# Attention's P and outputs transposed by DMA in a decoder layer on eight cores, with both key heads' value products in one step

### What does this kernel compute?

```python
def decoder_layer(x, ...):
    x = x + 0.5 * rms_norm(swiglu_ffn(rms_norm(x, ffn1_norm_pre), ffn1_w_up, ffn1_w_down), ffn1_norm_post)
    m, nk, nv, nc, ns = parallel_mixers(rms_norm(x, mix_norm_pre), w_in, attn_sinks, ...)
    x = x + rms_norm(m, mix_norm_post)
    x = x + 0.5 * rms_norm(swiglu_ffn(rms_norm(x, ffn2_norm_pre), ffn2_w_up, ffn2_w_down), ffn2_norm_post)

def sink_attend(q, k, v, mask, sinks):      # 8 query heads, 2 key heads, head size 64
    s = jnp.einsum('...qkgd,...skd->...kgqs', q, k) * (A_HEAD_DIM ** -0.5)
    s = jnp.where(mask, s, -jnp.inf)
    m = jnp.maximum(jnp.max(s, axis=-1, keepdims=True), sink)
    e = jnp.exp(s - m)
    p = e / (jnp.sum(e, axis=-1, keepdims=True) + jnp.exp(sink - m))
    return jnp.einsum('...kgqs,...skd->...qkgd', p.astype(v.dtype), v)

def parallel_mixers(h, ...):
    qa, ka, va, qkvb, zb, ab, bb, ga, gb = split_columns(h @ w_in)
    oa, new_k, new_v = swa_prompt(qa, ka, va, attn_sinks)            # branch A
    ob, new_s = gated_delta_chunked(q, k, v, g, beta, s0)            # branch B, chunks of 64
    merged = jax.nn.sigmoid(ga) * (oa @ w_branch_a) + jax.nn.sigmoid(gb) * (ob @ w_branch_b)
    return merged @ w_out, ...
```

### What does the change do?

For tiles 0 to 15, SyncE transposes `P` into `PT` with a DMA transpose once the exponentials of a key head are done, and `Obf` into `oast` with another, whose end it waits for before it issues the store. TensorE's transposes of both and the copies out of PSUM are gone for these tiles. Steps `b0`, `c0`, `b1`, `c1` and `od` become one step `cc`, in which the value products of both key heads go to banks 2 and 3, one reciprocal and one multiplication follow. Scores of the second key head now wait for the first head's exponentials, and the next tile's scores for `Obf`. The exponentials wait for the DMA that read the last tile's `P`. The fractions in `AT` and `PROJECT_SHIFT` are others. The sample tile (16) keeps its steps.

```diff
-ATT = ['a0', 'b0', 'c0', 'a1', 'b1', 'c1', 'od']
+ATT = ['a0', 'a1', 'cc']
+ATT_S = ['a0', 'a1', 'b0', 'b1', 'c0', 'c1']
 AT = {
-    'scan': {'sx': 0.115, 's1': 0.249, 's2': 0.402, 'sv': 0.524, 'sk': 0.600, 'so': 0.864, 'sn': 1.003},
-    'prep': {'dec': -0.008, 'kkt': 0.045, 'ntr': 0.194, 'l1': 0.293, 'l2': 0.405, 'l3': 0.503, 'l4': 0.626, 'l5': 0.645, 'yl': 0.818},
-    'attention': {'a0': 0.021, 'b0': 0.241, 'c0': 0.380, 'a1': 0.497, 'b1': 0.626, 'c1': 0.740, 'od': 0.929},
+    'scan': {'sx': 0.096, 's1': 0.249, 's2': 0.402, 'sv': 0.518, 'sk': 0.600, 'so': 0.874, 'sn': 1.003},
+    'prep': {'dec': -0.008, 'kkt': 0.058, 'ntr': 0.175, 'l1': 0.364, 'l2': 0.412, 'l3': 0.543, 'l4': 0.606, 'l5': 0.645, 'yl': 0.818},
+    'attention': {'a0': 0.018, 'a1': 0.400, 'cc': 0.741},
 }
-PROJECT_SHIFT = 0.081
+PROJECT_SHIFT = -0.002
...
     if step[0] == 'a':
         if g == 0 and 0 < d < SAMPLE:
-            q.wait_ge(*S['oa'].at(d - 1))
-            q.wait_ge(*S['onorm'].at(d - 1, 1))
+            q.wait_ge(*S['onorm'].at(d - 1))
         elif g == 1 and d < SAMPLE:
-            q.wait_ge(*S['ptA'].at(d))
-            q.wait_ge(*S['onorm'].at(d, 0))
+            q.wait_ge(*S['p_exp'].at(d, 0))
...
+def pe_values(q, k, d):
+
+    e, S = q.e, k.sig
+    gi, i, sl = where(d)
+    q.wait_ge(*S['p_exp'].at(d, 1))
+    q.wait_ge(*S['pe_free'].at(UNIT[('tm', gi, i)]))
+    if i > 0:
+        q.wait_ge(*S['pe_free'].at(UNIT[('tm', gi, i - 1)]))
+    q.wait_ge(*S['zero'].at() if d == 0 else S['vz'].at(d - 1))
+    for g in range(2):
+        q.wait_ge(*S['PT_in%d' % g].at(d))
         for c in range(4):
-            x = e.transpose(out=bank16(k, 2)[:, hcol(c)], in_=k.Obf[:, hcol(c)], identity=Cb(k, 'ident'))
-        x.then_inc(*S['att_mm'].by('o', d))
+            for kb in range(2):
+                x = e.matmul(k.ps[:, 2 + g, c * 65:(c + 1) * 65], lhsT=k.PT[g][:, c * 2 + kb, :], rhs=k.Vb[sl][:, i + kb, g, :],
+                             start=(kb == 0), stop=(kb == 1))
+    x.then_inc(*S['att_mm'].by('c', d))
...
     elif step[0] == 'a':
         q.wait_ge(*S['nmax'].at(d, g))
+        if d > 0:
+            q.wait_ge(*S['PT_in%d' % g].at(d - 1))
...
-    elif step == 'od':
-        q.wait_ge(*S['att_mm'].at('o', d))
-        if d >= 2:
-            q.wait_ge(*S['oa_out%d' % p].at(d - 2))
-        e.copy(out=k.oast[:, p, :, :], in_=bank16(k, 2)[:, 0:512].rearrange("p (c n) -> p c n", n=128)).then_inc(*S['oa'].by(d))
...
+def dve_values(q, k, d):
+    e, S = q.e, k.sig
+    q.wait_ge(*S['att_mm'].at('c', d))
+    O = k.ps[:, 2:4, 0:260].rearrange("p g (c n) -> p g c n", n=65)
+    rden = k.rden[:, :].rearrange("p (g c) -> p g c", c=4).unsqueeze(3)
+    q.wait_ge(*S['onorm'].so_far())
+    e.reciprocal(out=rden, in_=O[:, :, :, 64:65]).then_inc(*S['rden'].by(d))
+    q.wait_ge(*S['rden'].at(d))
+    if d > 0:
+        q.wait_ge(*S['oT_in%d' % ((d - 1) % 2)].at(d - 1))
+    e.tensor_tensor(out=k.Obf[:, :].rearrange("p (g c n) -> p g c n", c=4, n=64), in0=O[:, :, :, 0:64],
+                    in1=bc(rden, [128, 2, 4, 64]), op=ALU.mult).then_inc(*S['onorm'].by(d))
...
-        elif p[0] == 'D' and p[1] == ('od' if p[2] < SAMPLE else 'c1'):
+        elif p[0] == 'D' and p[1] in ('a0', 'a1') and p[2] < SAMPLE:
+            d, g = p[2], int(p[1][1])
+            q.wait_ge(*S['p_exp'].at(d, g))
+            if d > 0:
+                q.wait_ge(*S['att_mm'].at('c', d - 1))
+            e.dma_start_transpose(out=k.PT[g][:, :, :], in_=flat(k.P[g][:, :, :])).then_inc(*S['PT_in%d' % g].by(d))
+        elif p[0] == 'D' and p[1] == ('cc' if p[2] < SAMPLE else 'c1'):
             d = p[2]
             if d == SAMPLE:
                 q.wait_ge(*S['att_mm'].at('c', SAMPLE, 1))
                 sp_state_load(q, k, 2)
                 sp_state_load(q, k, 3)
-            q.wait_ge(*(S['oa'].at(d) if d < SAMPLE else S['oaS'].at(1)))
+                q.wait_ge(*S['oaS'].at(1))
+            else:
+                q.wait_ge(*S['onorm'].at(d))
+                if d >= 2:
+                    q.wait_ge(*S['oa_out%d' % (d % 2)].at(d - 2))
+                e.dma_start_transpose(out=k.oast[:, d % 2, :, :], in_=k.Obf[:, :]).then_inc(*S['oT_in%d' % (d % 2)].by(d))
+                q.wait_ge(*S['oT_in%d' % (d % 2)].at(d))
             e.dma_start(out=k.oa_d[d], in_=flat(k.oast[:, d % 2, :, :])).then_inc(*S['oa_out%d' % (d % 2)].by(d))
```

More of the change, by code:

```diff
@@ L356, in declare @@
         sig(name, 16)
-    for name in ('Xn_in', 'h1_out', 'oa_out', 'ob_out', 'hC_in', 'oC_in'):
+    for name in ('Xn_in', 'h1_out', 'PT_in', 'oT_in', 'oa_out', 'ob_out', 'hC_in', 'oC_in'):
         for i in range(2):
@@ L371, in declare @@
     for name in (
-            'small_exp', 'sq', 'root', 'sg', 'ssq2', 'pe_free', 'stc', 'silu', 'l2ln', 'rn', 'soft_a', 'd2s', 'eg', 'kdsc', 'nt',
-            'pt', 'xs', 'x1', 'sbf', 'osq', 'oln', 'orn', 'p_exp', 'ptA', 'oa', 'kct', 'sgate',
+            'small_exp', 'sq', 'root', 'sg', 'ssq2', 'pe_free', 'stc', 'silu', 'rn', 'soft_a', 'd2s', 'eg', 'kdsc', 'nt',
+            'pt', 'xs', 'x1', 'sbf', 'osq', 'oln', 'orn', 'p_exp', 'ptA', 'kct', 'sgate',
             'negA', 'sinks', 'recip', 'hb', 'hT', 'actT', 'r_sum', 'post', 'soft_v', 'spec', 'conv_s', 'conv', 'kqv', 'nn',
@@ L380, in declare @@
             'cvz', 'ssb', 'zk', 'kdm', 'mT',
-            'tr', 'g_mm', 'u_mm', 'out_mm', 'dense', 'sct_tr', 'l2_mm', 'dec_mm', 'gq', 'dn_tr', 'lvl_mm', 'scan_mm', 'att_mm',
+            'tr', 'g_mm', 'u_mm', 'out_mm', 'dense', 'dec_mm', 'gq', 'dn_tr', 'lvl_mm', 'scan_mm', 'att_mm',
             'gate_mm'):
@@ L747, in pe_attention @@
     gi, i, sl = where(d)
-    g = int(step[1]) if step != 'od' else 0
+    if step == 'cc':
+        pe_values(q, k, d)
+        return
+    g = int(step[1])
     rows = slice(g * 64, (g + 1) * 64)
@@ L801, in pe_attention @@
         q.wait_ge(*S['ptA' if g == 0 else 'ptD'].at(d))
[L802 to L824, removed]
@@ L825, in pe_attention @@
-        x.then_inc(*S['att_mm'].by('c', d, g))
-    else:
-        q.wait_ge(*S['onorm'].at(d, 1))
-        q.wait_ge(*S['ptD'].at(d))
+        q.wait_ge(*S['cvz'].at())
+        PT = k.PT[g][:, :, :].rearrange("p (c x) n -> p c x n", x=2)
+        for c in range(4):
+            r = HALVES[c % 2]
+            for x in range(2):
+                e.matmul(k.ps[r, base, hcol(c // 2)], lhsT=k.cb[:, CB['ones'], 0:64],
+                         rhs=PT[:, :, x, :].rearrange("p q (b c t) -> p q b c t", c=4, t=8)[:, :, :, c, :],
+                         start=(x == 0), stop=(x == 1))
@@ new lines, in pe_attention @@
+        e.matmul(bank(k, base + 1), lhsT=k.vdup[:, g, :], rhs=PT[:, :, 1, :], start=True, stop=False)
+        for b in range(16):
+            cols = slice((b % 4) * 32, (b % 4) * 32 + 32)
+            x = e.matmul(k.ps[:, base + 1, (b // 4) * 128 + (b % 4) * 32:(b // 4) * 128 + (b % 4) * 32 + 32], lhsT=k.cvd[:, b, g, :],
+                         rhs=PT[:, b // 4, 0, cols], start=False, stop=(b == 15))
+        x.then_inc(*S['att_mm'].by('c', d, g))
+def pe_values(q, k, d):
[8 more added lines that the diff above has]
+        q.wait_ge(*S['PT_in%d' % g].at(d))
@@ L841, in pe_cache_keys @@
     q.wait_ge(*S['ck_in'].at())
-    q.wait_ge(*S['oa'].at(SAMPLE - 1))
-    q.wait_ge(*S['onorm'].at(SAMPLE - 1, 1))
+    q.wait_ge(*S['onorm'].at(SAMPLE - 1))
     for half in range(2):
@@ L1063, in pe_mixer @@
                 pe_prep(q, k, d, step)
-            elif step in ATT:
+            elif step in ATT or step in ATT_S:
                 if d == SAMPLE and step == 'a0':
@@ L1745, in dve_step @@
         e.tensor_copy(out=k.PT[1][:, :, :], in_=bank16(k, att_bank(d, 1)).rearrange("p (c n) -> p c n", n=128)).then_inc(*S['ptD'].by(d))
+    elif step == 'cc':
+        dve_values(q, k, d)
     elif step[0] == 'c' and step != 'ck':
-        dve_values(q, k, d, g)
+        dve_values_sample(q, k, d, g)
 def dve_scan_sample(q, k, step, h):
@@ L1765, in dve_scan_sample, with dve_values_sample @@
         x.then_inc(*S['state'].by(h))
-def dve_values(q, k, d, g):
+def dve_values(q, k, d):
[10 more added lines that the diff above has]
+                    in1=bc(rden, [128, 2, 4, 64]), op=ALU.mult).then_inc(*S['onorm'].by(d))
+def dve_values_sample(q, k, d, g):
     e, S = q.e, k.sig
     q.wait_ge(*S['att_mm'].at('c', d, g))
[L1771 to L1780, removed]
     if g == 1:
@@ L2027, in pool_step @@
             e.tensor_copy(out=k.kT[1 - sl][:, 0:128], in_=k.kT[sl][:, 512:640]).then_inc(*S['kz'].by(d))
-    elif step == 'c1' and d < SAMPLE:
-        q.wait_ge(*S['att_mm'].at('c', d, 1))
+    elif step == 'cc':
+        q.wait_ge(*S['att_mm'].at('c', d))
         if i < 3 or d == SAMPLE - 1:
```

### What does the profiler show before the change?

How to read it: one execution, slowest core, us unless ns; L and a number is a source line. 1 busy time by engine, 2 the same in 40 slices (tenths; PEclk the granted TensorE clock), 3 DMA queues, 4 the chain that set the end, 5 groups by cost and what they waited for, 6 DMA issues and landing times.

```text
span 2020.4 us, 38354 instructions; the slowest of 8 cores (2010.7 to 2020.4 us)
## 1 busy us (share of the span) xinstructions
PE 1834.4 (91%) x14267; PEld 1058.9 (52%) x14267; DVE 784.6 (39%) x1413; ACT 800.6 (40%) x1590; POOL 398.9 (20%) x456
## 2 busy tenths in 40 slices
PE   5999989999868889889898876899999999999997
PEld 2444445555424656556666665555444444555553
DVE  2223232332245566575564645334432222222221
ACT  2324233423255566566564533244442132233221
POOL 1000010101122322322323334333341010101001
PEclk9999999999979999999898887899999999999999
DMA  8972050307210000000004173883489020202011
GB/s 155 190 165 100 11 144 22 108 13 161 83 51 22 9 7 28 12 7 15 10 7 44 49 135 103 200 225 127 119 190 212 20 94 21 95 21 94 23 42 42
DMA packets 66012, 160.55 MB, mean 79 GB/s; under 512 B 15395, under 2 KB 33315, under 8 KB 60806
## 3 DMA queue, kind: packets, MB, share of 16 engines
q1 hardware_dynamic: 48886, 107.12, 16.1%
q0 software_dynamic: 16944, 50.97, 15.6%
HBM read 168.37 MB, written 42.65 MB: 104 GB/s over the span
## 4 chain that ended last, share of the span: by engine, by line
PE 77%; DVE 6%; issue 6%; ACT 5%; DMA 3%; POOL 1%; DVEq 0%; SPq 0%; ACTq 0%; POOLq 0%; another core or an unknown queue 0%
PE ps L607 15%; PE ps L610 15%; PE ps L664 11%; PE ps L736 5%; PE ps L1099 5%; PE ps L573 3%; PE ps L1144 3%; PE ps L1106 2%; PE ps L906 2%; PE ps L936 1%; DVE acc L1608 1%; DMA Xr<-x_p 1%; PE ps L911 1%; PE ps L527 1%; DMA obC<-ob_d 1%
## 5 line engine op out<-in xcount | busy, mean ns | idle before, releaser
L607 PE MATMUL ps<-hT,wup 128*128 128x384 bf16 (+1 forms) x1760 | 362.3, 349 | 14.0 <-DMA wup<-w_up 6.6
L610 PE MATMUL ps<-hT,wup 128*128 128x384 bf16 (+1 forms) x1760 | 360.5, 348 | 0.0
L1543 DVE TENSOR_TENSOR actT<-ps,sg 128x384 bf16<-128x384 f32 (+1 forms) x220 | 134.1, 611 | 480.3 <-PE ps L610 414.8
L1885 POOL TENSOR_TENSOR Xr<-Xr,tmp 128x1024 f32<-128x1024 f32 x51 | 119.7, 2348 | 979.3 <-DVE tmp L1512 941.6
L1210 ACT ACTIVATE sg<-ps 128x384 bf16<-128x384 f32 (+1 forms) x220 | 117.0, 533 | 420.0 <-PE ps L607 416.6
L607 PEld LDWEIGHTS ps<-hT,wup 128*128 128x128 bf16 x1760 | 172.1, 98 | 166.9 <-issue 18.9
L664 PE MATMUL ps<-wdn,actT 128*128 128x512 bf16 x1144 | 251.0, 379 | 8.2 <-DVE actT L1543 8.2
L610 PEld LDWEIGHTS ps<-hT,wup 128*128 128x128 bf16 x1760 | 172.6, 98 | 152.5 <-issue 2.0
L736 PE MATMUL ps<-hB,wfm 128*128 128x512 bf16 (+1 forms) x840 | 181.2, 365 | 17.4 <-ACT acc L1262 7.6
L664 PEld LDWEIGHTS ps<-wdn,actT 128*128 128x128 bf16 x1144 | 110.6, 98 | 140.4 <-issue 11.2
L1193 ACT ACTIVATE junk<-ps 128x512 bf16<-128x512 f32 x102 | 60.8, 596 | 246.6 <-PE ps L664 160.9
(11 more groups left out here) (258 smaller groups left out, 2501.2 us busy)
## 6 DMA issues: line engine op xcount, KB each, us to landing
wup<-w_up POOLq DMA_DIRECT2D x22, 1024.0 KB, 21.5
x_d<-Xr SPq DMA_DIRECT2D x34, 512.0 KB, 4.7
Xr<-x_d SPq DMA_DIRECT2D x34, 512.0 KB, 4.5
Xr<-x_p SPq DMA_DIRECT2D x18, 512.0 KB, 5.1
Xn<-x_d SPq DMA_DIRECT2D x17, 512.0 KB, 5.1
y_p<-Xr SPq DMA_DIRECT2D x16, 512.0 KB, 2.7
Xn<-x_p SPq DMA_DIRECT2D x14, 512.0 KB, 6.7
wdn<-w_down POOLq DMA_DIRECT2D x4, 1536.0 KB, 61.9
```

The lines of the kernel that those rows point to most:

```text
L607: x = e.matmul(bank(k, b, T), lhsT=k.wup[:, j, 0, c, :], rhs=k.hT[:, c, 0:T], start=(c == 0), stop=(c == 7))
L610: x = e.matmul(bank(k, b + 1, T), lhsT=k.wup[:, j, 1, c, :], rhs=k.hT[:, c, 0:T], start=(c == 0), stop=(c == 7))
L1543: e.tensor_tensor(out=k.actT[:, j, 0:T], in0=bank(k, (i % 3) * 2 + 1, T), in1=k.sg[i % 2][:, 0:T], op=ALU.mult).then_inc(*S['actT'].by(w, ...
L1885: e.tensor_tensor(out=k.Xs4[s], in0=k.Xs4[s], in1=normed(k, ph, n), op=ALU.add).then_inc(*S['x_add'].by(ph, n))
```

### How long did it take before?

| what | value |
|---|---|
| time, median of 3 | 2032.02 us (2030.86 to 2033.13) |
| profiled execution, slowest core | span 2020.4 us (cores: 2010.7 to 2020.4 us) |
| PE busy | 1834.4 us, 91% of the span |
| DVE, ACT, POOL busy | 784.6 us (39%), 800.6 us (40%), 398.9 us (20%) |
| chain that ended last | PE 77%, DVE 6%, issue 6%, ACT 5%, DMA 3% |
| attention's tiles 0 to 15 | first exponential at 634.9 us, last copy to `oast` at 1208.9 us |

### Faster or slower?

The edit cost 0.84% of the run time.

The changed kernel takes 2050.23 us (median of 5 runs, 2045.58 to 2168.55) beside 2032.02 us (2027.14 to 2033.13): ratio 1.0084, interval 1.0068 to 1.0100, so it is slower by 0.84%, clear of the noise. The ratios here, unlike the medians, leave out the executions in which the cores of one die run at a lower clock, as in that of 2168.55 us; such executions came with either kernel.

What follows compares the result with a forecast made beforehand. The prediction took TensorE to bound the mixer. Work taken off (22 us) plus sooner answers (3) less moved steps (5) gave 20 us, so 2032 becomes 2012 us, range 1996 to 2046.

Steps and rivals of the forecast that it cites:

- TensorE bounds the mixer: In the mixer TensorE is busy 43 to 47 of every 50 us, clock 0.97 to 1.00; VectorE and ScalarE about 30.
- the work taken off: Tiles 0 to 15: transposes of P and Obf leave TensorE, 28.3 us busy plus 3.4 us waits, counted as 22 us.
- sooner answers: Mixer: ScalarE loses 25 us of copies and VectorE 11 us, so both answer TensorE's short waits sooner, taken as 3 us.
- moved steps: Steps given other places in the mixer may cost a few us; 5 us are taken off the saving.
- The landing time of a transpose: Between exponentials and value products of attention, a DMA transpose of P (256 KB) lands in an estimated 3 to 6 us.
- a room of 7.5 us: Second head's scores to products are 12 us apart; scores, maximum and exponentials take about 4.5, leaving a transpose some 7.5 us.
- the DMA engines are nearly idle: In the mixer the DMA engines' share is 0.02 to 0.09, so the added transposes fit within the room.
- The way to the other side: Transposes land after say 11 us; TensorE waits 3.5 us or more in each of 16 tiles: 2066 us; slower: chance 0.25.

### Why was the prediction wrong?

The forecast was 2012 us with a range of 1996 to 2046 us and a chance of 0.67 for faster. The kernel before takes 2032.02 us and the changed one 2050.23 us, slower by 0.84%.

**The main cause.** In tile 14 the two DMA transposes of attention's `P` meet the merge's weight loads, seven DMAs with 5.5 MB that GpSimd issues at 1145 us. A transpose that takes 3.1 us from issue to landing elsewhere takes up to 36.9 us there, and TensorE's value products wait for it in one piece, for 30.7 to 37.5 us on the eight cores and 36.9 us on the slowest. With these loads alone moved behind tile 15 the wait was 8.1 us on the slowest core (2.4 to 10.7 us on the eight) and the changed kernel took 2014.13 us, 0.9932 of the kernel before (0.9910 to 0.9954). With the 48 small stores that stand ahead of the transposes in SyncE's program moved instead, the wait was still 25.8 us and the ratio 1.0020. With both moved no wait was left, and the two executions that can be compared took 2004 and 2007 us.

**TensorE bounds the mixer: right.** With the change's new places of the other steps, tile 0 to tile 14 fell from 519.4 to 501.5 us on core 3: TensorE was busy for 16.6 us less and waited for 1.4 us less (62.2 us instead of 63.6). The 17.9 us are 20.5 us when carried from 14 to 16 tiles, beside a forecast of 20 us (22 for the work taken off, 3 for sooner answers, 5 taken off for moved steps). That they agree is in part luck, since the last of these terms was wrong. The forecast's 43 to 47 us of every 50 and clock of 0.97 to 1.00 were those of the fullest stretches; from 650 to 1150 us they are 40.5 to 47.1 us and 0.90 to 1.00.

**The landing time of a transpose: right as a rule, and the step that failed.** The forecast took 3 to 6 us for 256 KB, within a room of 7.5 us, and 3.1 us were measured; outside tile 14 TensorE waited 0.3 us in all for a transposed `P`. It then held that the DMA engines are nearly idle, share 0.02 to 0.09, for all 16 tiles. These were rows from 750 to 900 us. The kernel before had a share of 0.90 from 1150 to 1200 us, and its list of DMAs showed it too: its store of 128 KB to `oa_d` landed after 1.7 us in the median and 19.1 us at most, for tile 14. That store was harmless because TensorE did not wait for it. The change made TensorE wait for a DMA there, and the one slow landing of the kernel set its price.

**The way to the other side: right kind, wrong shape.** It was a landing of 11 us in every tile, 56 us in waits and a time of 2066 us. What came was one tile with a wait of 37 us. The 34.4 us lost between tiles 14 and 15, in the mean of the eight cores, outweighed the 17.3 us won up to there; on core 3 they were 26.5 and 17.9 us.

**Moved steps cost 5 us: wrong in sign.** At the old places of scan, preparation and projections the changed kernel, weight loads moved, took 2050.85 us (1.0102 of before), and tile 0 to tile 14 535.3 us instead of 501.5. TensorE's waits rose from 62.2 to 85.7 us there, and the granted clock fell from 0.96 to 0.92: the same work kept the engine busy for 449.2 us instead of 438.5. The new places on the kernel before, with the transposes on TensorE, made it slower as well, 2047.28 us (1.0075). The forecast counted the removed transposes as pure saving; they had also been what TensorE did while VectorE and ScalarE copied the last step of DeltaNet's chain, where its waits rose from 14.1 to 41.9 us without them and were 23.7 us at the new places. The saving exists only with the other work spread anew.

**What stays open.** From the sample tile's first maximum to the end, behind the wait, the changed kernel took 805.4 us against 803.0 in the mean of the eight cores, and 806.9 against 800.3 on core 3, with a granted clock of 0.70 against 0.80 from 1250 to 1300 us there; no run isolated this. The weight loads moved also sped up the kernel before, to 0.9954 (0.9941 to 0.9967), some 9 us. Of these the traces show 3.9 us between tiles 0 and 16 in the mean of the cores; a wait of 4.1 us in which TensorE waited for nothing that the profile shows, gone with the loads moved, stood on core 3 alone. Against that the change with the loads moved is at 0.9932 / 0.9954 = 0.998, and the intervals overlap, so its net worth in timed runs is not shown beyond that; tile 0 to tile 16 took 570.5 us against 578.6 in the mean of the cores. With the small stores moved too it was at about 0.989, from two executions, and the kernel before was not run with the small stores moved. That transposes are hurt so much because they go as 256-byte packets that take turns with larger ones was read from packet counts and times (24 ns a packet alone, 208 ns beside the loads); no run changed the packet size.

### What carries over to other kernels?

Before a compute step is made to wait for a DMA, look at the busiest stretch in which that DMA will run and at the longest landing of its neighbours on the same queue, not at the median; and look at who else issues loads there and whether these can go later. Before work is taken off a busy engine, ask what it stood between: in a chain of dependent steps it hides the answers of other engines, and without other work put in its place it turns into waits and a lower clock. A change with two parts can lose with either and win with both, so measure the four combinations, with the collision taken out.

### What did the runs show of the hardware?

- A DMA transpose of a 128 x 1024 bf16 tile within SBUF (256 KB) took 1.23 us of SyncE to issue and landed 3.1 us behind the start of its issue; one of 128 x 512 took 1.19 us and 2.5 us. A plain store of 128 KB took 0.32 us and 1.7 us. The issue hardly depends on the size between these two.
- It goes as packets of about 256 B (246 B in the mean of what the transposes added). Beside 5.5 MB of weight loads from GpSimd it landed after up to 36.9 us on the slowest core, and issuing a single one held SyncE for 21.3 us; everything behind it in SyncE's program was late too.
- The Trainium skill, "DMA: Bandwidth & Descriptors", section "Rules for kernel authors", says, in its row on transposes that corrupt each other from different queues, that a transpose next to ordinary DMAs needs nothing. That is a rule for right data; the time was another matter here, 36.9 us beside the weight loads against 3.1 us.
- TensorE's granted clock was 0.50, the lower of its two levels (1.2 GHz), from 1165 to 1200 us on the slowest core, where the engine was busy for 3.0 of 35 us, and 1.00 from 1205 to 1210 us. From tile 0 to tile 14 on core 3 the mean clock was 0.96 in the changed kernel, with 62.2 us of waits, and 0.92 with the same work at the old places and 85.7 us of waits.
